# A two-block transformer kernel: four modulation pieces summed by GpSimd, and five waits reordered

**Trace summary.** The page is one execution under the profiler, slowest core; times in us unless marked ns, Lnnn a source line. Parts: engine busy times, 40 slices in busy tenths (PEclk is TensorE's granted clock), DMA queues, the critical chain, the costliest instruction groups (busy, mean ns, idle before and its releaser), DMA issues.

```text
span 1506.4 us, 32392 instructions
## 1 busy us (share of the span) xinstructions
PE 1333.5 (89%) x13176; PEld 795.2 (53%) x13176; DVE 532.3 (35%) x1077; ACT 467.1 (31%) x787; POOL 0.2 (0%) x4
## 2 busy tenths in 40 slices
PE   8999989999799899699999898879979699778995
PEld 7998679997588663234444343324434244232441
DVE  5843658785578652021211211111212121111122
ACT  5733444552446642121222222112212112112222
POOL 0000000000000000000000000000000000000000
PEclk9999999999999999999999999989999999999997
DMA  7431794454683299997999999999999999999995
GB/s 300 164 113 57 326 388 173 176 199 183 251 335 113 112 353 372 429 405 327 424 399 428 427 427 428 428 427 429 428 425 429 427 427 427 428 426 429 424 427 244
DMA packets 36421, 509.69 MB, mean 338 GB/s; under 512 B 4112, under 2 KB 4240, under 8 KB 5520
## 3 DMA queue, kind: packets, MB, share of 16 engines
q1 hardware_dynamic: 36336, 508.39, 81.4%
HBM read 507.33 MB, written 1.05 MB: 337 GB/s over the span
## 4 chain that ended last, share of the span: by engine, by line
PE 64%; DMA 24%; ACT 5%; DVE 4%; issue 2%; SPq 0%; DVEq 0%; ACTq 0%
PE acc L1233 18%; DMA low<-in_w 17%; PE acc L1250 10%; PE acc L476 8%; DMA low<-in_stream 5%; PE acc L1223 4%; PE acc L1208 3%; PE acc L512 3%; DMA high_part<-in_w 2%; PE acc L929 1%; ACT w_hi L1383 1%; PE acc L965 1%; PE acc L1215 1%; PE acc L513 1%; PE acc L447 1%
## 5 line engine op out<-in xcount | busy, mean ns | idle before, releaser
L1233 PE MATMUL acc<-low,high_part 128*32 128x512 f32 x2720 | 333.8, 623 | 63.7 <-DMA low<-in_w 52.7
L1233 PEld LDWEIGHTS acc<-low,high_part 128*32 128x32 f32 x2720 | 96.7, 112 | 257.8 <-issue 180.8
L2306 DVE TENSOR_SCALAR high_part<-acc 128x256 f32<-128x256 f32 x53 | 22.5, 424 | 547.2 <-PE acc L1233 547.2
L1250 PE MATMUL acc<-low,high_part 128*32 128x256 f32 x2752 | 158.2, 381 | 3.0 <-DMA low<-in_w 2.9
L1389 DVE TENSOR_TENSOR w_lo<-low,w_hi 128x4096 fp32r<-128x4096 f32 x30 | 132.5, 4423 | 40.8 <-ACT w_hi L1383 40.3
L1768 ACT ACTIVATE high_part<-high_part 128x256 f32<-128x256 f32 x53 | 22.1, 417 | 392.0 <-DVE high_part L2306 392.0
L1383 ACT ACTIVATE w_hi<-low 128x4096 fp32r<-128x4096 f32 x28 | 101.4, 3627 | 76.5 <-DMA low<-in_stream 70.7
L1250 PEld LDWEIGHTS acc<-low,high_part 128*32 128x32 f32 x2752 | 84.7, 110 | 70.1 <-issue 14.3
L1233 PE MATMUL acc<-high_part 128*32 128x512 f32 x672 | 85.9, 635 | 19.5 <-DMA high_part<-in_w 17.0
L1223 PE MATMUL acc<-high_part 32*128 32x256 f32 x864 | 77.1, 425 | 14.4 <-ACT high_part L1781 11.1
L476 PE MATMUL acc<-x_hi,w_hi 128*128 128x256 f32 x352 | 85.7, 285 | 0.0
(11 more groups left out here) (478 smaller groups left out, 1848.3 us busy)
## 6 DMA issues: line engine op xcount, KB each, us to landing
low<-in_w SPq DMA_DIRECT2D x154, 2048.0 KB, 27.6
low<-in_stream SPq DMA_DIRECT2D x46, 2048.0 KB, 8.3
high_part<-in_w SPq DMA_DIRECT2D x38, 2048.0 KB, 27.6
high_part<-in_natb SPq DMA_DIRECT2D x1, 2048.0 KB, 17.7
high_part<-in_rows SPq DMA_DIRECT2D x1, 1536.0 KB, 13.6
high_part<-in_x SPq DMA_DIRECT2D x2, 512.0 KB, 4.5
out<-high_part SPq DMA_DIRECT2D x2, 512.0 KB, 2.7
high_part<-in_consts SPq DMA_DIRECT2D x1, 868.0 KB, 11.7
```

The costliest lines, as they stand in the source:

```text
L1233: last = mm(flat[32 * q:32 * q + 32, 2048:2560], XG[:, b, 32 * kk:32 * kk + 32], wp[:, 2048 * b + 512 * q:2048 * b + 512 * q + 512], start ...
L1250: last = mm(flat[32 * q:32 * q + 32, 2816:3072], AT[:, 128 * (c % 2) + 32 * (c // 2):128 * (c % 2) + 32 * (c // 2) + 32], wp[:, 1024 * (c ...
L2306: ts(GLU, flat[:, 2048:2304], 7.0, None, ALU.min).then_inc(S("glu"), 1)
```

**Old kernel.**

| what | value |
|---|---|
| time, median of 3 runs | 1508.35 us (1507.32 to 1509.23) |
| the profiled execution, its own time | 1508.59 us |
| its span | 1506.4 us |
| TensorE (PE) busy | 1333.5 us, 89% |
| VectorE (DVE) busy | 532.3 us, 35% |
| ScalarE (ACT) busy | 467.1 us, 31% |
| GpSimd (POOL) busy | 0.2 us, 4 instructions |
| HBM read | 507.33 MB, 337 GB/s over the span |
| chain that ended last | PE 64%, DMA 24%, ACT 5%, DVE 4%, issue 2% |

**Task.**

```
# first block, end
h = rmsnorm(x, w_norm_ffn)
u = causal_dwconv(h @ w_ffn_up, w_ffn_conv); gate, val = split(u, 2)
x = x + (silu(gate) * val) @ w_ffn_down
x = rmsnorm(x, w_norm_final)
# second block
mod = silu(c) @ w_ada + b_ada            # c: 1 x 1024, w_ada: 1024 x 6144
sh1, sc1, gt1, sh2, sc2, gt2 = split(mod, 6)
h  = rms_norm(x, g_pre_mix) * (1 + sc1) + sh1
mix = concat([diff_attention(h @ w_in), neighbourhood_attention(h @ w_in)]) @ w_out
x  = x + gt1 * rms_norm(mix, g_post_mix)
h2 = rms_norm(x, g_pre_ffn) * (1 + sc2) + sh2
x  = x + gt2 * rms_norm(moe_ffn(h2, ...), g_post_ffn)
```

**Patch.** Four things are done to the modulation. The first four of the twelve pieces hold 512 columns by all 1024 rows each (before: 256 rows by 2048 columns). GpSimd multiplies such a piece by silu(c), folds it in three additions from 4096 to 512 columns, and TensorE sums the result over the partitions by one product with ones. The slot is free when GpSimd is through with it. Two of these pieces are loaded earlier in the order.

The reordered waits: `ada(7)` stands between the high and the low products of the first up piece; the end of the down projection adds the residual by tile, and the roots of the final norm and of norm 3 are made together from squares of x and of x times its weight, with one product to fill TensorE ahead of the transposes and one weight conversion behind the norm; in the output projection a conversion stands behind the y parts; the last norm pair (m and 4) goes tile by tile; and a conversion of ScalarE and the modulation of VectorE change places with their neighbours.

```diff
-for _part, _ns in (("inp", range(PIN)), ("ada", (7, 9, 11, 13, 15, 17, 19, 14, 37, 34, 36, 41)), ("mo", (8, 10)),
+for _part, _ns in (("inp", range(PIN)), ("ada", (7, 11, 9, 15, 13, 19, 17, 14, 37, 34, 36, 41)), ("mo", (8, 10)),
...
+            if part == "ada" and j < 4:
+                return S("ada_sum"), j + 1
...
-            for piece_ in (("inp", 5), ("inp", 6), ("ada", 0), ("mo", 0), ("ada", 1), ("ada", 2), ("mo", 1), ("ada", 3), ("ada", 4),
-                           ("up", 0), ("ada", 5), ("ada", 6), ("ada", 7)):
+            for piece_ in (("inp", 5), ("inp", 6), ("ada", 0), ("ada", 1), ("mo", 0), ("ada", 2), ("ada", 3), ("ada", 4), ("mo", 1),
+                           ("ada", 5), ("up", 0), ("ada", 6), ("ada", 7)):
...
+        @block.gpsimd
+        def _(g):
+            link = linked(g, "pool_chain")
+            tt = g.tensor_tensor
+            g.wait_ge(S("xT"), 4)
+            g.wait_ge(*step("silc"))
+            for j in range(4):
+                w = piece(g, N_OF["ada", j])
+                w3 = three(w, KC)
+                link(tt(w3, w3, silc.unsqueeze(2).broadcast_to([P, KC, 512]), ALU.mult))
+                link(tt(w[:, 0:2048], w[:, 0:2048], w[:, 2048:4096], ALU.add))
+                link(tt(w[:, 0:1024], w[:, 0:1024], w[:, 1024:2048], ALU.add))
+                if j == 3:
+                    g.wait_ge(S("ada"), 1)
+                tt(ADA_SUM[j], w[:, 0:512], w[:, 512:1024], ALU.add).then_inc(S("ada_sum"), 1)
...
             def ada(j):
-                g = j // 4
+                g, q = divmod(j, 4)
+                if j < 4:
+                    pe.wait_ge(S("ada_sum"), j + 1)
+                    mm(bank(ADA_BANK[g])[32 * q:32 * q + 32], ones[:, 0:32], ADA_SUM[j], start=True, stop=True).then_inc(S("ada"), 1)
+                    return
...
             pe_norm(2)
-            ada(7)
...
-                up(j, i0 + j, LO[N_OF["up", j] % NSLOT1], HI[(i0 + j) % 2], norm=2 if j == 0 else None)
+                up(j, i0 + j, LO[N_OF["up", j] % NSLOT1], HI[(i0 + j) % 2], norm=2 if j == 0 else None,
+                   between=(lambda: ada(7)) if j == 0 else None)
...
             ada(9)
+            pe.wait_ge(S("xw"), T)
+            keep_busy(0, 1, NLASTING)
             pe_norm(3)
...
-            keep_busy(7, 10, NLASTING)
-            pe_norm(4)
+            keep_busy(7, 6, NLASTING)
+            pe_norm_by_tile()
...
             for t in range(T):
                 a.wait_ge(S("xf"), t + 1)
-                f(XN[:, t, :], X[:, t, :], ACT.Square, accum_out=ssq[:, t:t + 1]).then_inc(S("ssq"), 1)
-            a.wait_ge(S("rinv"), NORMS.index("f") + 1)
-            f(rstd, mean, ACT.Sqrt).then_inc(S("rstd"), 1)
-            act_norm(3, GW1, MODC[:, 0:8])
+                f(at(base + 4096 + 1024 * t, 1024), X[:, t, :], ACT.Square, accum_out=ssq[:, t:t + 1]).then_inc(S("ssq"), 1)
+                a.wait_ge(S("xw"), t + 1)
+                f(at(base + 6144 + 1024 * t, 1024), XN[:, t, :], ACT.Square, accum_out=ssq[:, T + t:T + t + 1]).then_inc(S("ssq"), 1)
+            a.wait_ge(S("rinv"), ROOTS.index(3) + 1)
+            f(ROOT4, VAR4, ACT.Sqrt).then_inc(S("rstd"), 1)
+            act_hT(3, GW1, MODC[:, 0:8])
...
-            modulation(1)
             w_lo(i_up)
             w_lo(i_up + 1)
+            modulation(1)
...
-            for j in range(2, PDN + 1):
+            for j in range(2, PDN):
                 w_lo(SPLIT.index(N_OF["dn", 0]) + j)
-            residual("down_done", "xf", (0, 1, 2, 3))
+            v.wait_ge(S("rows_in"), 16)
+            for t in range(T):
+                for h in range(2):
+                    v.wait_ge(S("down_done"), 2 * t + h + 1)
+                    last = tt(X[:, t, 512 * h:512 * h + 512], X[:, t, 512 * h:512 * h + 512], bank(2 * t + h), ALU.add)
+                last.then_inc(S("xf"), 1)
+                v.wait_ge(S("xf"), t + 1)
+                tt(XN[:, t, :], X[:, t, :], WFIN, ALU.mult).then_inc(S("xw"), 1)
...
             for t in range(T):
-                stt(X[:, t, :], X[:, t, :], rstd[:, t:t + 1], WFIN, ALU.mult, ALU.mult).then_inc(S("x3"), 1)
-            v.wait_ge(S("x3"), T)
+                ts(XN[:, t, :], XN[:, t, :], ROOT4[:, 2 + t:3 + t], None, ALU.mult).then_inc(S("xn"), 1)
             i_in2 = SPLIT.index(N_OF["in2", 0])
-            dve_rstd(link, 3)
             dve_hT(3, GW1, MODC[:, 0:8])
             split_hT(link, 3)
+            w_lo(i_in2)
...
-            rows_lo(N_OF["out", 0], OUT_HI[0], "out_w_hi0", 1, "out_w_lo0")
             v.wait_ge(*step("yd_hi"))
...
               .then_inc(*signal("yd_lo"))
+            rows_lo(N_OF["out", 0], OUT_HI[0], "out_w_hi0", 1, "out_w_lo0")
```

More of the change, by code:

```diff
@@ L90, in S @@
             return sems[name]
-        NORMS = [1, 2, "f", 3, "m", 4, "e"]
-        SQUARES = dict(zip(NORMS, np.cumsum([T, T, T, T, 4, T, 4]).tolist()))
+        NORMS = [1, 2, 3, "m", 4, "e"]
+        SQUARES = dict(zip(NORMS, np.cumsum([T, T, 2 * T, 4, 4, 4]).tolist()))
+        ROOTS = [1, 2, 3, ("m", 0), ("m", 1), (4, 0), (4, 1), "e"]
         STEPS = dict(
@@ L179, in first_block_and_moe @@
         u8, v8, e8 = small(8), small(8), small(8)
+        VAR4, ROOT4 = GCOL[:, 0:4], GLAST[:, 0:4]
         PAIR = small(8)
@@ L206, in first_block_and_moe @@
         ADA_BANK = (6, 7, 7)
+        ADA_SUM = [at(base + 2048 + 512 * (j % 3), 512) for j in range(4)]
         MODR = [at(base + 3584, 512), at(WORK + 5632, 512), at(EX + 4096, 512)]
@@ L375, in _ @@
             expert_piece(0, 3)
-            sp.wait_ge(S("x4"), T)
+            sp.wait_ge(S("x4"), 2 * T)
             sp.wait_ge(S("b1_parts"), B1PARTS)
@@ L431, in pe_norm, with pe_norm_by_tile @@
                     last.then_inc(S("xT"), 1)
+        def pe_norm_by_tile():
+            for t in range(T):
+                nc.tensor.wait_ge(S("xn"), 3 * T + t + 1)
+                for k in range(KC):
+                    last = nc.tensor.transpose(flat[:, 1024 * t + 128 * k:1024 * t + 128 * k + 128],
+                                               XN[:, t, 128 * k:128 * k + 128], ident)
+                    if k % 4 == 3:
+                        last.then_inc(S("xT"), 1)
         def hT_ready(pe, i):
@@ L462, in out_lo, with split_columns @@
             return last
-        def split_columns(i, slot, hi, regions, norm=None, past_up=None):
+        def split_columns(i, slot, hi, regions, norm=None, past_up=None, between=None):
             first = [len(regions) == 2 or j % 2 == 0 for j in range(len(regions))]
@@ L486, in split_columns @@
             last.then_inc(S("hi_used"), 1)
+            if between is not None:
+                between()
             nc.tensor.wait_ge(S("lo_ready"), i + 1)
@@ L895, in _, with up @@
             pe_norm(2)
-            ada(7)
-            def up(j, i, slot, hi, norm=None, past_up=None):
+            def up(j, i, slot, hi, norm=None, past_up=None, between=None):
                 o = 512 * (4 + 2 * (j % 2))
                 regions = [(flat[:, o + 256 * c:o + 256 * c + 256], slice(128 * c, 128 * c + 128), None) for c in range(4)]
-                split_columns(i, slot, hi, regions, norm, past_up)[-1].then_inc(S("up"), 1)
+                split_columns(i, slot, hi, regions, norm, past_up, between)[-1].then_inc(S("up"), 1)
             i0 = SPLIT.index(N_OF["up", 0])
@@ L1139, in _ @@
             out_lo(1, 1)
-            keep_busy(7, 10, NLASTING)
-            pe_norm(4)
+            keep_busy(7, 6, NLASTING)
+            pe_norm_by_tile()
             wr = three(vec("router"), KC)
-            for b in range(4):
-                pe.wait_ge(S("hT_act" if b % 2 else "hT_dve"), 2 * 1 + b // 2 + 1)
-                for k in (2 * b, 2 * b + 1):
+            for b, evacuated in enumerate(("hT_dve", "hT_act")):
+                pe.wait_ge(S(evacuated), 2 * 1 + T)
+                for k in range(4 * b, 4 * b + 4):
                     q = k % 4
-                    last = mm(flat[32 * q:32 * q + 32, 2048:2304], wr[:, k, :], HT[:, k, :], start=(k < 4), stop=(k >= 4))
+                    last = mm(flat[32 * q:32 * q + 32, 2048:2304], wr[:, k, :], HT[:, k, :], start=(b == 0), stop=(b == 1))
             last.then_inc(*signal("lgp"))
@@ L1348, in act_rstd @@
             act_square(i)
-            a.wait_ge(S("rinv"), NORMS.index(i) + 1)
+            a.wait_ge(S("rinv"), ROOTS.index(i) + 1)
             a.activation(rstd, mean, ACT.Sqrt).then_inc(S("rstd"), 1)
@@ L1363, in act_norm, with act_hT @@
         def act_norm(i, scale, shift):
+            act_rstd(i)
+            act_hT(i, scale, shift)
+        def act_hT(i, scale, shift):
             a = nc.scalar
-            act_rstd(i)
             for b in (1, 3):
@@ L1406, in dve_rstd @@
             v.reciprocal(mean, mean).then_inc(S("rinv"), 1)
-            v.wait_ge(S("rstd"), NORMS.index(i) + 1)
+            v.wait_ge(S("rstd"), ROOTS.index(i) + 1)
             for t in range(T):
@@ L1449, in _ @@
```

(107 more changed lines are left out.)

**Estimate beforehand.** Nothing bound by one engine throughout: to about 575 us TensorE, conversions and loads take turns, then experts' weights stream at 427 GB/s. Terms 8, 7.5, 4 and 2 sum to 21.5 us, less 2.5, giving 1489 us, range 1480 to 1501.

**Effect.** Run time stayed within half a per cent, down by 0.36%.

The changed kernel took 1502.47 us (median of 7 runs, 1501.65 to 1504.29) against 1508.65 us before (by now also the median of 7 runs): a ratio of 0.9964, 95% interval 0.9952 to 0.9975. It is faster by 6 us where 19 were forecast, and lies 1.5 us above the range. Its profiled execution has a span of 1501.0 us.

What follows compares the result with a forecast made beforehand.

Steps and rivals of the forecast that it cites:

- the front: Around the modulation pieces, ahead of the up products: fewer TensorE products, load waits removed, modulation product moved; 8 us gained.
- the products taken from TensorE: Modulation pieces: four of eight products replaced by four single ones, taken at half a piece each; 4 us gained.
- two waits on loads: TensorE's waits of 1.52 and 1.20 us at the modulation pieces go, as idle DMA engines before 150 us carry pieces earlier.
- The modulation's place: The 3.33 us load wait now lies behind the first high-part products, but the norm's split it hid comes out; 1.5 us.
- The end of the down projection: One conversion behind the norm, residual by tile, both roots from one round: about 6 us; faster TensorE rows 1.5; stage 7.5.
- the faster clock: Down projection's end: transposes and modulation product, 3.68 and 2.90 us, may run like their likes, 1.97 and 1.92; 1.5 us.
- The output projection: A conversion of 4.33 us ahead of the y part that TensorE waits for is reordered; 4 us gained.
- The last norms: The last pair of norms, ending at 554.46 us, goes tile by tile and loses about 2 us.
- The pass from the router to the end: Experts' weights stream at 427 GB/s without a break, so gains ahead of the expert stage should reach the end undiminished.
- The strongest way to the other side: GpSimd at four times DVE's time needs 33 us per piece; fourth sum some 60 us late, end near 1549; slower 0.08.

**Why the prediction was wrong.**

The forecast was 1489 us, in a range of 1480 to 1501; measured were 1502.47. The direction was right, the size was a third. The direction owes much to luck: a swap that the forecast did not price brought about 5 of the 6 us.

**The main cause.** GpSimd's long instructions and VectorE's instructions that work from SBUF to SBUF exclude each other for as long as one of them lasts. Two small instructions of VectorE on the path of the attention of the first block took 8.61 us in place of 0.61 while GpSimd worked on its fourth piece, the four behind them 4.84 in place of 1.79, and TensorE stood still for 11.21 us. With the fourth piece's product and folds left out, all work from the first up product to the router came 12 to 13 us earlier, and the kernel took 1487.34 us (ratio 0.9871 to the kernel before, where the whole change has 0.9964). With the whole GpSimd part undone and the other changes kept, it took 1495.59 us (ratio 0.9930). So the offload as built costs 5 us by the ratios, and 8.8 us in the two profiled executions.

In the profiled executions the whole outcome adds up from the starts of the down products and the marks behind them. Up to the first down product, the swap on ScalarE brought 5.2 us (333.6 to 328.4 us, that swap alone in the kernel before), the other reordered waits cost 4.4 (332.8 us with all of them and no GpSimd part), and the GpSimd part cost 8.3 (341.1 us): 7.5 us behind. The reordered waits after that brought 12.3 us, and the lead was 4.8 us at the router. Set against the forecast, the GpSimd part missed by 15 us (6.7 to be gained, 8.3 lost), the other waits ahead of the down products by 6 (1.5 to be gained, 4.4 lost) and those behind by 1 (13.5 and 12.3), while the swap brought 5 that the forecast had not counted.

**The step that failed is the front, everything up to the up products, with 8 us to be gained: it put what GpSimd's work does to VectorE at nothing.** The change came to its first down product 7.5 us later than the kernel before. The forecast counted for GpSimd only how long a piece takes, and when its sum is ready. That was about right: 16 us was the estimate; the last two pieces took 15.5 us each, the fourth sum was ready at 162.7 us, and TensorE never waited for one. The gain itself was priced too high: 4 us for the products taken from TensorE and 2.7 us for two waits on loads (1.52 and 1.20 us). The kernel with the fourth piece's GpSimd work left out started its down products 3.9 us before the one without any GpSimd part, for both terms together; and the wait of 1.52 us is also gone in the kernel before with ScalarE's swap alone. What was left out altogether is what GpSimd does to its neighbour. The Trainium skill, in "SBUF — State Buffer", section "Who interferes with whom", says that an instruction of VectorE with two SBUF inputs contends with one of GpSimd that reads SBUF, that one in a 2-port mode contends with GpSimd too, that whoever issues first has the shared pair for the whole instruction, and that the other fully blocks. The trace agrees, on both sides: a conversion of 4.42 us took 8.67, and a fold of 4.58 us took 8.65 when the conversion had begun first. Had that page been held against the diff, the four pieces' time on GpSimd, some 60 us, would have been searched for instructions of VectorE from SBUF to SBUF that are on the path.

**The modulation's place (1.5 us gained from moving ada(7)) was wrong in sign.** Moving ada(7) between the high and the low products took away the wait of 3.33 us for a load. But its sum is added on VectorE, and that addition had been put behind the conversion of the second up piece, which waits for a load: TensorE stood still for 5.32 us and had a granted clock of 0.83 over the window from 220 to 240 us. With the addition between the two conversions the kernel took 1494.83 us (ratio 0.9916), 7 us less by the ratios. Ahead of both conversions it gave 1501.69 us, no gain. To put ada(7) back to its old place was not tried.

**What was not priced.** The diff also moves ScalarE's conversion of the second input piece behind the gate instructions. In the kernel before, that swap alone gave 1501.35 us (ratio 0.9967), as much as the whole change. The forecast passed over it; without it the range would have been missed by some 5 us more.

**What was right, and how far.** The end of the down projection: 7.5 us forecast, 7.8 measured from the first down product to the first product of the second block (83.0 us before and 75.2 after). In this stretch the faster clock took 2.8 us from TensorE's rows, not 1.5: the transposes fell from 3.68 to 1.97 us and the modulation product from 2.97 to 1.92. But not all of it was kept. Right behind the first products of the second block TensorE waited twice for VectorE's `x_lo`, 2.9 us in all, which the kernel before does not, and at the next modulation product, `ada(11)`, the gain since the first down product was 6.4 us. The output projection: 4 us forecast, 4.3 measured (the wait ahead of its first product fell from 4.82 to 0.49 us). The last norms: 2 us forecast, 1.7 measured, from the end of the output products (lead 4.1 us) to the first products of the router with 32 rows (5.8). In the router, where the granted clock from 560 to 570 us was 0.50 and 0.97 before, 1.0 us of this was lost again. The pass from the router to the end: the lead was 4.8 us at the last step of the router and 5.4 at the end, undiminished as forecast. The stream of the experts' weights is not without a break, though: in the slice from 678 to 716 us the kernel before moved 327 GB/s where later slices have 427, and the changed one 326.

The strongest way to the other side, that GpSimd needs twice its time and its sums come late, did not happen; GpSimd hurt by being busy, not by being late.

**What to carry to other kernels.**

Work given to an idle GpSimd is not free for VectorE: look up in the trace which of VectorE's instructions fall into GpSimd's time, whether they read and write SBUF only, and whether one of them is on the path; then put GpSimd's work where they are not, as here cutting it smaller shortened each hold but not the time. When an instruction in a queue is moved, go through what it waits for and what waits for it in all orders: here one place of three was right, and it was worth 7 us, where the whole change had brought 6. Price every line of a diff, the small swaps too; taking a copy of 0.36 us out from behind a conversion that waits for a load was worth 5 us.

**What the runs showed of the hardware.**

A held instruction is not shown as idle but as long. Timelines of VectorE and GpSimd in the changed kernel, where each holds the other in turn:

```profile
87.07 8.67 DVE L1417 TENSOR_TENSOR w_lo<-low,w_hi 128x4096 fp32r<-128x4096 f32 x1
95.66 5.08 DVE L1942 TENSOR_TENSOR high_part<-high_part 128x512 f32<-128x512 f32 x1
...
120.88 0.69 DVE L1989 TENSOR_TENSOR low<-low,acc 128x512 f32<-128x512 f32 x1 [0.27 <-PE acc L743]
```

```profile
84.44 7.02 POOL L1856 TENSOR_TENSOR low<-low,high_part 128x4096 f32<-128x4096 f32 x1 [84.01 <-DMA low<-in_stream]
91.54 8.65 POOL L1857 TENSOR_TENSOR low<-low 128x2048 f32<-128x2048 f32 x1
...
119.38 4.59 POOL L1857 TENSOR_TENSOR low<-low 128x2048 f32<-128x2048 f32 x1
```

The conversion (4.42 us by itself) waits until GpSimd's product ends at 91.46 us and then runs; the fold (4.58 us) waits for it; the next addition (0.69 us) waits for the fold. An addition with one input in PSUM (acc) at 120.88 us keeps its 0.69 us although a fold of GpSimd runs beside it. GpSimd took 7.02 us for a product of 4096 columns with a broadcast operand and 4.58 us for an addition of 2048 columns of two full ones, so a column cost 1.7 ns in the one and 2.2 ns in the other.
